# Two more early loads for the expert stage, and router logits that start on half of their input

## The chip, the cores and the metric

The kernel runs on one core of a Trainium2 chip. The metric is the device time of one execution in microseconds (us), the median of the runs shown. Its engines are TensorE (PE; PEld is its weight load), VectorE (DVE), ScalarE (ACT), GpSimd (POOL) and SyncE (SP), which issues most of the transfers; 16 DMA engines move the data.

## The reference

The computation is a first block (a mixer with Fourier mixing, neighbourhood attention and a short convolution, then a mixture of experts) and a second block of two layers (feed-forward, attention, feed-forward each), on 256 tokens of width 1024, all in float32. The part that the change touches is the mixture of experts:

```python
def hier_moe(t, w_rg, b_rg, w_re, b_re, w_gate, w_up, w_down):
    g_logits = (t @ w_rg + b_rg)                       # 4 groups
    g_idx = jnp.argmax(g_logits, axis=-1)
    e_logits = (t @ w_re + b_re).reshape(n_tok, 4, 8)  # 32 experts
    e_sel = take e_logits of the token's group
    top_v, top_i = lax.top_k(e_sel, 2)
    pair_w = softmax(g_logits)[g_idx] * softmax(top_v)
    combine = one_hot(expert ids) weighted by pair_w   # (tokens, 32)
    for e in range(32):
        he = jax.nn.silu(t @ w_gate[e]) * (t @ w_up[e])   # width 512
        y = y + combine[:, e:e + 1] * (he @ w_down[e])
```

Each expert has three matrices of 1024 x 512 or 512 x 1024, 2.1 MB each, and they must all be read from memory once: 32 x 6.3 MB = 201 MB.

## The kernel before

The stages follow one another: conditioning and mixer, router, experts, then the six stages of the second block. Every engine has its own program; they meet at semaphores.

*The experts.* A step takes two experts, so there are 16 steps. Tokens of an expert (at most 64) are gathered by matmuls with a one-hot matrix (`gather`, L1904), multiplied with gate and up (`gate_up`, L1930), turned (`turn`), multiplied with down (`down_product`, L1991; L1979 in the last step), and scattered back (`scatter`, L1952). One step needs 12 loads (`LOADS`) of 128 x 2048 float32, 1 MB each: m = 0 to 3 gate, 4 to 7 up, 8 to 11 down. `SLOTS` names their places: three in RAW, four in SPLIT, five in R. After each pair of slots is read, TensorE adds 2 to the semaphore `used`, and SP, which works through its loads strictly in order, waits in `step_loads` (L1746) until the step before has read slot m, and then loads it for the next step.

*The first loads.* The 12 loads of step 0 (L1751 to L1762) go out when their memory is free of the mixer's data: the first seven after attention's scores are done and `fb_full` has its last count, m = 7 after the last turn of attention weights (`pt_full`), and m = 8 to 11, which lie in R where `w_out` is, after the fourth output product (`y_done` 4, products L1673). After the router's logits are done (`router_read`: `lg_full` 4) two loads of step 1 go to places that serve only once, `MORE`: XT2, which held the turned x, and SLOT14. The rest of step 1, from m = 2, waits on `used`.

*The router.* x plus the mixer's output is turned by TensorE (`turn_x`, L1621), eight 128x128 pieces per tile of 128 tokens, four into each of two PSUM banks. For tile 0 ScalarE copies the two banks to XT2 (L2051), for tile 1 VectorE does (L2090), each copy adding 1 to `tm`. `router(t)` (L1627) then multiplies eight pieces of 128 rows with the 36 columns of router weights. Before `router(1)` TensorE waits for both copies (`tm` 2*KT+3). The chain that picks groups and experts (from L2095 on) runs on VectorE, some 30 small operations one after another; TensorE ranks the tokens (L2168 to L2172), VectorE makes the one-hot matrices (L1828), and the gather begins.

*Memory that the change touches.* XL holds the low halves of the turned x in the mixer; in the expert stage only its first 512 columns are used (`CMS`). HH and HL are buffers of the feed-forward stages, MR holds rows of the conditioning at the end of R, and the first 1280 columns of MASK the constants of the Fourier mixing. The feed-forward down products (L265) stream HH and HL.

Of the kernel before, what the change touches and what calls it, by code (L numbers as in the profile page):

```python
# [19 lines left out]
f32 = mybir.dt.float32  # L20
f32r = mybir.dt.float32r
# [3 lines left out]
KT = D // 128  # L25
T = 256
# [18 lines left out]
N_MASK = 1536  # L45
# [3 lines left out]
SR = 2048  # L49
# [1151 lines left out]
def first_mixer(nc, M, A, rope_act, rope_dve):  # L1201
# [302 lines left out]
    def pe():  # L1504
# [120 lines left out]
        def router(t):  # L1625
            for k in range(KT):
                mm = e.matmul(PS[:, 2 + t, 0:NL], M.XT2[:, k, 128 * t:128 * t + 128], M.WRS[:, k, :],  # L1627
                              start=k == 0, stop=k == KT - 1)
            mm.then_inc(M.moe.lg_full, 1)
# [63 lines left out]
        turn_x(1, (0, 1))  # L1693
        e.wait_ge(s.tm, 2 * KT + 3)
        router(1)
# [4 lines left out]
def experts(nc, M, A):  # L1700
# [12 lines left out]
    assert N_SLOTS == LOADS  # L1713
    MORE = [M.XT2.rearrange("p k t -> p (k t)"), M.SLOT14]
    NL = N_GROUPS + EXPERTS
# [17 lines left out]
    def passes(first, end):  # L1733
# [15 lines left out]
        def sync():  # L1749
            if first == 0:  # L1750
                for m in range(LOADS):  # L1751
# [3 lines left out]
                    if m == 3:  # L1755
                        sp.wait_ge(M.mix.fb_full, N_USES)
                    if m == 7:
                        sp.wait_ge(M.att.pt_full, 16)
                    if m == 8:
                        sp.wait_ge(M.mix.y_done, 4)  # L1760
                    load(0, m)
                M.router_read(sp)  # L1762
                for m in range(len(MORE)):
                    load(1, m, MORE[m], M.mix.w_first[m])
                step_loads(0, 1, 0, done=len(MORE))
# [142 lines left out]
        def w_loaded(i, odd, m):  # L1908

            start = isinstance(i, int) and i == 0  # L1910
            if m < len(MORE) and start and odd:
                e.wait_ge(M.mix.w_first[m], 32)
                return MORE[m]
# [268 lines left out]
def program(nc, A, out):  # L2182

    with ExitStack() as c:
        M = Names()

        def sb(name, shape, dtype=f32):
            return c.enter_context(nc.sbuf_tensor(name, shape, dtype))
# [14 lines left out]
        M.GC = sb("GC", [128, N_GC])  # L2203
        M.XH, M.XL = sb("XH", [128, KT, T], f32r), sb("XL", [128, KT, T], f32r)
        M.RAW = sb("RAW", [128, 2, SLOT])
        with nc.sbuf_tensor("SPLIT", [128, 4 * SLOT], f32) as M.SPLIT:
            pass
        M.HI, M.LO = sb("HI", [128, 2, SLOT], f32r), sb("LO", [128, 2, SLOT], f32r)
        M.R = sb("R", [128, 11776])
        M.MASK = sb("MASK", [128, N_MASK])  # L2210
# [7 lines left out]
        M.NM, M.SM, M.RC = ([stats[:, 4 * n + b:4 * n + b + 1] for b in range(4)] for n in range(3))  # L2218
        M.HH, M.HL = sb("HH", [128, 2, T], f32r), sb("HL", [128, 2, T], f32r)
        M.FLAG = sb("FLAG", [1, 1], i32)  # L2220
# [311 lines left out]
```

## Time and profile before

| | us |
|---|---|
| median of 3 runs | 1936.45 |
| lowest and highest of the runs | 1935.86, 1939.63 |
| the profiled execution, its own time | 1936.95 |
| its span, from the first to the last instruction | 1935.1 |
| busy: TensorE, VectorE, ScalarE, GpSimd | 1843.1, 883.8, 730.4, 107.6 |

Times within the trace count from the first instruction of the span; the profiled execution took 1.8 us more than its span. Busy shares are averages over stages with different limits: which wait ends last in a stage is what bounds it. "PEclk" or the fourth last column of a stretch is TensorE's granted clock as a share of full speed.

### The profile page before, as it was taken

The page shows a single profiled execution, that of the slowest core. Times are in us where ns is not written, and L with a number is a line of the kernel's source. Part 1 is how long each engine was busy: PE and PEld are TensorE (multiplying, and loading weights), DVE is VectorE, ACT ScalarE, POOL GpSimd, SP SyncE. Part 2 cuts the span into 40 slices and gives each one's busy share as a digit, 9 for nine tenths or more (in the row PEclk, how much of TensorE's full clock was granted, in tenths as well). Part 3 has the DMA queues.
Part 4 walks back from the last instruction along what each step waited for, and adds up shares of the span by engine and source line. Part 5 has one row for each costly group of instructions (what it writes and reads, how often), then busy time and mean ns, then how long its engine had stood idle before and what let it go on. Part 6 is the DMA issues. An engine that isn't in the chain of part 4 may idle for free.

```text
span 1935.1 us, 29860 instructions
## 1 busy us (share of the span) xinstructions
PE 1843.1 (95%) x11586; PEld 1423.9 (74%) x11586; DVE 883.8 (46%) x1274; ACT 730.4 (38%) x1168; POOL 107.6 (6%) x112
## 2 busy tenths in 40 slices
PE   5999899999999979999999999999999998899998
PEld 2876544434444359998899996899989997759998
DVE  4243322222122154455877773545555544635454
ACT  3353222212112144434555552444444443634433
POOL 1010000000000000001212210000000001200000
PEclk8999899999999989999999999999999998999999
DMA  9865499999999965666754542566466655026653
GB/s 375 302 239 202 164 415 420 421 422 422 422 423 422 421 203 174 195 177 165 218 150 116 149 108 65 148 179 194 130 197 194 181 172 208 1 72 189 193 177 107
DMA packets 317322, 441.92 MB, mean 228 GB/s; under 512 B 11846, under 2 KB 270406, under 8 KB 289350
## 3 DMA queue, kind: packets, MB, share of 16 engines
q1 hardware_dynamic: 314424, 431.59, 64.5%
q0 software_dynamic: 2560, 8.40, 1.3%
q10 hardware_dynamic: 272, 1.05, 0.2%
q8 instruction: 42, 0.69, 0.2%
q14 instruction: 24, 0.19, 0.0%
HBM read 439.95 MB, written 1.05 MB: 228 GB/s over the span
## 4 chain that ended last, share of the span: by engine, by line
PE 78%; DMA 13%; DVE 4%; ACT 2%; POOL 1%; issue 1%; SPq 0%; POOLq 0%; DVEq 0%; ACTq 0%
PE PS L255 26%; PE PS L265 12%; DMA R<-w_up 10%; PE PS L349 10%; PE PS L1930 6%; PE PS L1541 4%; PE PS L1991 3%; PE PS L1904 2%; PE PS L636 1%; PE PS L1673 1%; PE PS L1042 1%; PE PS L421 1%; DMA R<-w_ada 1%; DMA R<-w_down 1%; PE PS L495 1%
## 5 line engine op out<-in xcount | busy, mean ns | idle before, releaser
L255 PE MATMUL PS<-XH,HI 128*128 128x256 f32 x1408 | 401.8, 285 | 1.1 <-DVE XL L129 1.0
L255 PE MATMUL PS<-XL,HI 128*128 128x256 f32 x1408 | 400.6, 285 | 0.0
L255 PE MATMUL PS<-XH,LO 128*128 128x256 f32 x1408 | 400.4, 284 | 0.0
L255 PEld LDWEIGHTS PS<-XH,HI 128*128 128x128 f32 x1408 | 272.0, 193 | 6.5 <-issue 2.5
L255 PEld LDWEIGHTS PS<-XL,HI 128*128 128x128 f32 x1408 | 272.0, 193 | 3.8
L255 PEld LDWEIGHTS PS<-XH,LO 128*128 128x128 f32 x1408 | 272.0, 193 | 0.0
L189 DVE TENSOR_TENSOR LO<-RAW,HI 128x2048 fp32r<-128x2048 f32 x84 | 192.6, 2293 | 117.2 <-ACT HI L178 117.2
L198 ACT ACTIVATE HI<-RAW 128x1024 fp32r<-128x1024 f32 x88 | 93.8, 1065 | 293.6 <-PE PS L265 293.6
L222 DVE TENSOR_TENSOR LO<-RAW,HI 128x1024 fp32r<-128x1024 f32 x88 | 107.8, 1225 | 195.0 <-ACT HI L198 195.0
L1930 PE MATMUL PS<-SPLIT,ARENA 128*64 128x512 f32 x512 | 169.7, 594 | 10.9 <-DMA R<-w_up 10.9
L178 ACT ACTIVATE HI<-RAW 128x2048 fp32r<-128x2048 f32 x88 | 167.9, 1908 | 3.8 <-DMA RAW<-ffn_w_in 2.3
L265 PE MATMUL PS<-LO,HH 128*128 128x512 f32 x352 | 139.2, 395 | 0.0
L265 PE MATMUL PS<-HI,HL 128*128 128x512 f32 x352 | 139.1, 395 | 0.0
L265 PE MATMUL PS<-HI,HH 128*128 128x512 f32 x352 | 139.1, 395 | 0.0
L349 PE MATMUL PS<-HI,XL 128*128 128x384 f32 x384 | 135.0, 352 | 2.5 <-DVE LO L336 2.2
L349 PE MATMUL PS<-HI,XH 128*128 128x384 f32 x384 | 129.8, 338 | 0.0
L349 PE MATMUL PS<-LO,XH 128*128 128x384 f32 x384 | 129.5, 337 | 0.0
L1930 PEld LDWEIGHTS PS<-SPLIT,ARENA 128*64 128x64 f32 x512 | 53.7, 137 | 84.6 <-issue 60.3
L1930 PE MATMUL PS<-RAW,ARENA 128*64 128x512 f32 x368 | 109.1, 593 | 0.0
L1991 PE MATMUL PS<-R,ARENA 128*64 128x512 f32 x480 | 106.3, 595 | 0.1
L1835 DVE TENSOR_TENSOR ARENA<-ARENA,PS 128x512 f32<-128x512 f32 x16 | 17.3, 1083 | 195.0 <-ACT ARENA L1783 195.0
L1930 PEld LDWEIGHTS PS<-RAW,ARENA 128*64 128x64 f32 x368 | 34.7, 137 | 70.3 <-issue 70.2
(341 smaller groups left out, 2936.9 us busy)
## 6 DMA issues: line engine op xcount, KB each, us to landing
RAW<-ffn_w_in SPq DMA_DIRECT2D x176, 512.0 KB, 5.1
R<-w_down SPq DMA_DIRECT2D x64, 1024.0 KB, 17.4
SPLIT<-w_up SPq DMA_DIRECT2D x48, 1024.0 KB, 22.8
RAW<-w_gate SPq DMA_DIRECT2D x46, 1024.0 KB, 20.0
RAW<-ffn_w_out SPq DMA_DIRECT2D x88, 512.0 KB, 3.5
RAW<-a_w_in SPq DMA_DIRECT2D x69, 512.0 KB, 5.2
R<-w_ada SPq DMA_DIRECT2D x24, 1024.0 KB, 7.6
SPLIT<-w_gate SPq DMA_DIRECT2D x16, 1024.0 KB, 22.0
```

Of the source, the lines that this page charges most:

```text
L178: a.activation(M.HI[:, j, 0:2048], M.RAW[:, j, 0:2048], ACT.Copy).then_inc(s.gu_hi[j], 1)
L189: v.tensor_tensor(M.LO[:, j, 0:2048], M.RAW[:, j, 0:2048], M.HI[:, j, 0:2048].bitcast(f32), ALU.subtract).then_inc(s.gu_lo[j], 1)
L198: a.activation(dn(M.HI, j), dn(M.RAW, j), ACT.Copy).then_inc(s.dn_hi[j], 1)
L222: v.tensor_tensor(dn(M.LO, j), dn(M.RAW, j), dn(M.HI, j).bitcast(f32), ALU.subtract).then_inc(s.dn_lo[j], 1)
L255: m = e.matmul(GU[j][:, T * q:T * q + T], gu(w, j)[:, q, k, :], x[:, k, :], start=(k == 0 and n == 0), stop=(k == KT - 1 and n == 2))
L265: m = e.matmul(Y[:, 2 * t + q], h[:, j, 128 * t:128 * t + 128], dn(w, j)[:, 512 * q:512 * q + 512], start=first and n == 0, stop=last and ...
L349: m = e.matmul(FB[t][:, 0:AW], x[:, k, 128 * t:128 * t + 128], part(w, slot)[:, k].rearrange("p g n -> p (g n)"), start=(k == 0 and n == 0 ...
L421: return e.matmul(SCORES[h][t][:, g * w:(g + 1) * w], QT[64 * h:64 * h + 64, j, g, 128 * t:128 * t + 128], KTT[64 * h:64 * h + 64, j, g, 0 ...
L1541: mm = e.matmul(FB[n % 2][:, 256 * m:256 * m + 256], l, r, start=(k == 0 and q == 0), stop=(k == KT - 1 and q == 2))
L1904: m = e.matmul(PS[:, 4 + k // 4, 128 * (k % 4):128 * (k % 4) + 128], XN[:, t, 128 * k:128 * k + 128], M.OH[:, par, t], start=t == 0, stop= ...
L1930: mm = e.matmul((GB, UB)[m // 4][CAP * x:CAP * x + CAP], M.XG[:, k, CAP * x:CAP * x + CAP], w[x][:, 512 * kk:512 * kk + 512], start=k == 0 ...
L1991: mm = e.matmul(PS[CAP * x:CAP * x + CAP, 2 + q, :], M.HT[:, 128 * f + CAP * x:128 * f + CAP * x + CAP], w[x][:, at:at + 512], start=f == ...
```

## The change

Four things are different. (1) `MORE` has four places instead of two: columns 512 to 2560 of SPARE, which is one range over the neighbouring buffers XL, HH and HL, and columns 10240 to 12288 of R_MASK, which reaches over the end of R (where MR lies) into the first 512 columns of MASK. (2) The loads m = 2 and m = 3 of step 1 go there, the first ahead of load 7 of step 0, the second ahead of load 8, after waits for `gb_done` 4 (the four gate copies) and `rows_in` (small copies out of MR). They count on `x_in` and `c_in`, semaphores that the start of the kernel used. `step_loads` of step 1 then starts at m = 4. (3) HH and HL move from behind STATS to the place behind XL, so that buffers from RAW on lie 4 KB per partition further. (4) `router(1)` waits for the first copy before its first piece and for the second copy before its fifth.

```diff
         def router(t):
             for k in range(KT):
+                if t and k % 4 == 0:
+                    e.wait_ge(s.tm, 2 * KT + 2 + k // 4)
                 mm = e.matmul(PS[:, 2 + t, 0:NL], M.XT2[:, k, 128 * t:128 * t + 128], M.WRS[:, k, :],
                               start=k == 0, stop=k == KT - 1)
...
         turn_x(1, (0, 1))
-        e.wait_ge(s.tm, 2 * KT + 3)
         router(1)
...
-    MORE = [M.XT2.rearrange("p k t -> p (k t)"), M.SLOT14]
+    MORE = [M.XT2.rearrange("p k t -> p (k t)"), M.SLOT14, M.SPARE[:, 512:512 + SR], M.R_MASK[:, 5 * SR:6 * SR]]
+    MORE_IN = [M.mix.w_first[0], M.mix.w_first[1], M.mix.x_in, M.mix.c_in]
...
                     if m == 7:
+                        load(1, 2, MORE[2], MORE_IN[2])
                         sp.wait_ge(M.att.pt_full, 16)
                     if m == 8:
+                        sp.wait_ge(M.mix.gb_done, 4)
+                        sp.wait_ge(M.moe.rows_in, 16 * 12)
+                        load(1, 3, MORE[3], MORE_IN[3])
                         sp.wait_ge(M.mix.y_done, 4)
                     load(0, m)
                 M.router_read(sp)
-                for m in range(len(MORE)):
-                    load(1, m, MORE[m], M.mix.w_first[m])
+                for m in range(2):
+                    load(1, m, MORE[m], MORE_IN[m])
                 step_loads(0, 1, 0, done=len(MORE))
...
             if m < len(MORE) and start and odd:
-                e.wait_ge(M.mix.w_first[m], 32)
+                e.wait_ge(MORE_IN[m], 32)
                 return MORE[m]
...
-        M.XH, M.XL = sb("XH", [128, KT, T], f32r), sb("XL", [128, KT, T], f32r)
+        M.XH = sb("XH", [128, KT, T], f32r)
+        with nc.sbuf_tensor("SPARE", [128, 3072], f32) as M.SPARE:
+            pass
+        M.XL, M.HH, M.HL = sb("XL", [128, KT, T], f32r), sb("HH", [128, 2, T], f32r), sb("HL", [128, 2, T], f32r)
...
+        with nc.sbuf_tensor("R_MASK", [128, 11776 + N_MASK], f32) as M.R_MASK:
+            pass
         M.R = sb("R", [128, 11776])
         M.MASK = sb("MASK", [128, N_MASK])
...
-        M.HH, M.HL = sb("HH", [128, 2, T], f32r), sb("HL", [128, 2, T], f32r)
```

The order in which SP issues its loads, without the waits, around the first twelve loads of the experts (names are target and source), before:

```order
L1741 DMA SPLIT<-w_up 128x2048 x3
L1741 DMA R<-w_up 128x2048
L1741 DMA R<-w_down 128x2048 x4
L1741 DMA ARENA<-w_gate 128x2048 x2
L1741 DMA RAW<-w_gate 128x2048
L1741 DMA SPLIT<-w_gate 128x2048
L1741 DMA SPLIT<-w_up 128x2048 x3
```

and after the change:

```order
L1743 DMA SPLIT<-w_up 128x2048 x3
L1743 DMA SPARE<-w_gate 128x2048
L1743 DMA R<-w_up 128x2048
L1743 DMA R_MASK<-w_gate 128x2048
L1743 DMA R<-w_down 128x2048 x4
L1743 DMA ARENA<-w_gate 128x2048 x2
L1743 DMA SPLIT<-w_up 128x2048 x3
```

The gate loads m = 2 and 3 of step 1 no longer stand behind the ARENA pair in RAW and SPLIT, but ahead of the last up load and ahead of the down loads of step 0, in SPARE and R_MASK.

TensorE, from the router's logits of tile 1 to the ranking of the tokens, with the semaphores each waits for (m_tm counts VectorE's copies, e_sel the routing), before:

```order
L1627 MATMUL PS<-ARENA 128x36 [waits m_tm]
L1627 MATMUL PS<-ARENA 128x36 x7
L2168 MATMUL PS<-ARENA,MASK 128x32 [waits e_sel]
L2168 MATMUL PS<-ARENA,MASK 128x32
L2170 MATMUL PS<-ARENA 128x32
```

and after the change:

```order
L1629 MATMUL PS<-ARENA 128x36 [waits m_tm]
L1629 MATMUL PS<-ARENA 128x36 x3
L1629 MATMUL PS<-ARENA 128x36 [waits m_tm]
L1629 MATMUL PS<-ARENA 128x36 x3
L2174 MATMUL PS<-ARENA,MASK 128x32 [waits e_sel]
```

One wait ahead of eight products has become two, each ahead of four.

## Rows read from the trace of the kernel before

**Rows 1.** The page's chain that ended last, shares by engine and by line.

```profile
PE 78%; DMA 13%; DVE 4%; ACT 2%; POOL 1%; issue 1%; SPq 0%; POOLq 0%; DVEq 0%; ACTq 0%
PE PS L255 26%; PE PS L265 12%; DMA R<-w_up 10%; PE PS L349 10%; PE PS L1930 6%; PE PS L1541 4%; PE PS L1991 3%; PE PS L1904 2%; PE PS L636 1%; PE PS L1673 1%; PE PS L1042 1%; PE PS L421 1%; DMA R<-w_ada 1%; DMA R<-w_down 1%; PE PS L495 1%
```

**Rows 2.** Stretches: busy by engine, then granted clock, DMA share, GB/s.

```profile
253.00:673.00 420.00, 405.25 (x2102) 184.42 (x2098) 94.16 (x126) 82.50 (x197) 0.00 (x0) 1.00 1.01 421
```

**Rows 3.** The chain in order of time: start us, length us, what.

```profile
222.79 6.46 PE PS L1904 x32
...
243.13 3.77 PE PS L1904 x32
...
248.03 7.09 PE PS L1991 x32
255.11 13.74 PE PS L1930 x64
...
283.32 13.73 PE PS L1930 x64
...
410.40 24.48 DMA R<-w_up
...
662.41 20.98 DMA R<-w_down
```

**Rows 4.** TensorE's waits: total us, times, longest us.

```profile
PE PS L1930 <- DMA R<-w_up: 10.9, 9, 1.3
```

**Rows 5.** SP's timeline, 164 to 260 us: start us, us, line, loads.

```profile
164.19 1.48 SPq L1741 DMA_DIRECT2D SPLIT<-w_up  x3
...
207.87 2.00 SPq L1741 DMA_DIRECT2D R<-w_down  x4
215.05 1.10 SPq L1741 DMA_DIRECT2D ARENA<-w_gate  x2
236.31 0.33 SPq L1741 DMA_DIRECT2D RAW<-w_gate  x1
...
239.74 3.76 SPq L1741 DMA_DIRECT2D SPLIT<-w_up  x3
...
251.72 4.25 SPq L1741 DMA_DIRECT2D R<-w_down  x4
```

**Rows 6.** Stretches around the two restarts of the transfers.

```profile
225.00:230.00 5.00, 5.00 (x28) 4.40 (x28) 0.00 (x0) 2.21 (x7) 0.00 (x0) 0.66 0.00 2
...
237.00:252.50 15.50, 15.38 (x94) 8.20 (x92) 1.58 (x3) 4.76 (x13) 0.00 (x0) 1.00 1.00 399
...
237.00:238.50 1.50, 1.50 (x10) 0.53 (x8) 0.00 (x0) 0.00 (x0) 0.00 (x0) 1.00 0.87 153
252.50:254.50 2.00, 2.00 (x12) 0.59 (x10) 0.00 (x0) 0.00 (x0) 0.00 (x0) 1.00 0.83 234
```

**Rows 7.** Timeline around the router, 192 to 217 us.

```profile
193.06 1.08 ACT L1363 ACTIVATE ARENA<-PS 128x512 f32<-128x512 f32 x2 [8.13 <-PE PS L1683]
...
207.68 1.87 PE L1627 MATMUL PS<-ARENA 128*128 128x36 f32 x16
...
210.05 1.29 DVE L2090 COPY ARENA<-PS 128x512 f32<-128x512 f32 x2 [0.76 <-PE PS L1621]
...
211.40 3.63 PE L1627 MATMUL PS<-ARENA 128*128 128x36 f32 x16 [0.94 <-DVE ARENA L2090]
211.43 2.23 ACT L2054 ACTIVATE ARENA<-X,RS 128x1024 f32<-128x1024 f32 x1 [0.95 <-POOL RS L2076]
```

**Rows 8.** Stretches of 0.5 us in which the clock changes.

```profile
211.00:211.50 0.50, 0.10 (x1) 0.10 (x1) 0.34 (x2) 0.07 (x1) 0.40 (x1) 0.79 1.12 475
228.00:228.50 0.50, 0.50 (x5) 0.50 (x4) 0.00 (x0) 0.09 (x1) 0.00 (x0) 0.64 0.00 0
```

**Rows 9.** The page's costliest groups, the feed-forward down products.

```profile
L265 PE MATMUL PS<-LO,HH 128*128 128x512 f32 x352 | 139.2, 395 | 0.0
L265 PE MATMUL PS<-HI,HL 128*128 128x512 f32 x352 | 139.1, 395 | 0.0
```

## The prediction

> **What bounds the kernel now.** I first read the page's chain of waits [rows 1]: TensorE carries 78% of it and one kind of transfer, R<-w_up, 10.5%; that is the expert stage, and everything in the change lies just ahead of it or in its first two steps. The table of stretches says how full the transfer engines are there: 421 GB/s with a share of 1.01 from 253 to 673 us [rows 2]. One load of this stage is 128x2048 float32, 1.049 MB, so 2.49 us at that rate; a step needs 12 of them, 29.9 us. TensorE alone needs less: the first products of steps 1 and 2 start at 255.11 and 283.32, a step of 28.2 us [rows 3]. So the transfers lose nothing and gain nothing on TensorE for seven steps, then they fall behind, and from the load issued at 410.40, which lands about 434.9 [rows 3], TensorE waits: 9 waits of 1.2 us on average for R<-w_up, 10.9 us in all [rows 4]. The end of the stage is the end of a transfer: the last w_down is issued at 662.41 and lands at 683.39, and the last down product can only follow [rows 3]. What moves the end of the kernel is therefore the point from which the transfer stream runs without a hole, and how many loads are still to come at that point.
>
> Where is that point? SP's own timeline [rows 5] gives it. The two loads of step 1 into ARENA are issued at 215.05 and the engines run empty: 2 GB/s in the 5 us from 225 [rows 6]. Then SP waits for TensorE to finish with slots: a pair of gate loads at 236.31, the up loads from 239.74, the down loads from 251.72. The fine stretches [rows 6] show the two restarts: only 153 GB/s on average from 237.0 to 238.5, and again 234 from 252.5 to 254.5. After that no hole. So the last hole is at the four down loads of step 1: they wait until TensorE has done the first half of the down product of step 0, which began at 248.03. Both holes together are over at 254.5.
>
> **The sixteen slots.** Two gate loads of step 1 leave the row behind the first `used` wait and go ahead, one into SPARE at 165.7 (behind the up loads issued at 164.19), one into R_MASK after the gates are copied. The loads to RAW and SPLIT that stood behind the ARENA pair go; the down loads keep their place behind the up loads, and their wait.
>
> Moved forward, the two cost nothing: SPARE lengthens by 2.49 us a burst that no one waits for (step 0 reads none of it before its first product), and SP stands idle until 207.87 anyway. R_MASK needs the fourth gate copy, done at 194.14 (the two copies of 1.08 us start at 193.06 [rows 7]); the down loads queued behind it wait for the fourth output product until 207.87 [rows 5]. Cover: 13.7 us. If that cover went, the down loads would slide, but step 0 reads them only at 248.03.
>
> What they save: before, six loads (15 us) were to be moved between the first restart and the down loads; now there are four, starting 3.43 us later (239.74 instead of 236.31). The first restart showed data 0.7 us after the issue at 236.31, and lost about another 0.9 us to its slow beginning (153 instead of 421 GB/s for 1.5 us) [rows 5, 6]. The four end at 239.74 + 0.7 + 0.9 + 4 x 2.49 = 251.3. The down loads still may not be issued before 251.72. So the two loads were paid for in a stretch that would otherwise stand empty, and 5 us of transfers turn into 3.4 us of a later start and a wider hole ahead of the down loads. What follows, the down loads and everything in the loop, is the same list of loads from the same release. MORE slots serve once; from step 2 on the waits are as before.
>
> A small remainder: at 251.72 the old tail and the new start overlap. Six loads are 6.29 MB; 399 GB/s over 15.5 us [rows 6] is 6.18 MB by 252.5, so 0.11 MB is old in what follows. From 252.5 to 254.5, at 234 GB/s, 0.47 MB moved, so 0.36 MB new by 2.78 us after issue. The fresh restart delivered 0.23 MB by 238.5, 2.19 us after its issue, and at 421 GB/s would have 0.48 MB at 2.78 us. Difference 0.12 MB, 0.28 us. Bounds: 0, if a restart is what it is whatever the tail, and 0.6 us, twice what I read. I take 0.28.
>
> **The router.** TensorE waits for the second copy of the turned x before it starts the logits of tile 1; now it starts at the first. One wait of eight products became two waits of four. The two copies start at 210.05 and take 1.29 us together; the products started at 211.40 and took 3.63 us [rows 7]. The start moves by one copy, about 0.64 us, to 210.76; the first four take half of 3.63, until 212.6, and the second copy is ready at 211.36, so the second wait costs nothing. The logits end 0.64 us earlier. Everything to the first expert product hangs on them by single steps: the chain goes through VectorE, TensorE and VectorE again, and the gather starts at 222.79 [rows 3]. ScalarE's 2.23 us scaling ends at 213.66 [rows 7], ahead of its next use, and so hides nothing. This 0.64 us goes through to 251.72, hence to the whole stream.
>
> The clock bears on it. The granted clock was 1.00 until about 211.3 (0.79 in the half microsecond from 211.0), then 0.50, which is 1.2 GHz, and came back at about 228.36 (0.64 in the one from 228.0) [rows 8]. The 32 gathers took 6.46 us at the low level and 3.77 in the next step [rows 3]. If the return stays at 228.36, 0.64 us more of the gather runs at half speed and 0.32 us is lost again, leaving some 0.32. If it moves along with the work, all 0.64 stays. Over many executions I expect the second as the mean and take 0.64, with 0.32 as the low end. The Trainium skill, TensorE: Matmul & The Clock Gate, Part 1, says that activity opens the gate and that the moment depends on where the kernel's work happens to fall; by that rule the return need not follow the gather in a single execution, which would give 1935.8 instead of 1935.5 there; the one return in this trace can't tell the two.
>
> **Sum.** 0.64 + 0.28 = 0.92 us less. From the profiled execution, 1936.95 (span 1935.1 and 1.8 around it), this gives 1936.0; that execution is 0.5 above the median of the runs, 1936.45, from which it gives 1935.5. I predict 1935.5. Bounds of the terms: 0.32 + 0 = 0.3 and 0.64 + 0.6 = 1.2, or 1935.2 to 1936.1. The three runs shown spread over 3.8 us, so I call 0.2%, 3.9 us, what a measurement of this kernel tells from no change.
>
> **Rivals.**
> *The slots pay in full.* If the stream at 251.72 had a backlog, two loads fewer are 2 x 2.49 = 4.97 us, and the 10.9 us of waits for R<-w_up and the last landing all shift: 0.64 + 4.97 gives 1930.8. For it: the share of 1.01 and the waits [rows 2, 4]. Against: the dip at 252.5 to 254.5 [rows 6], which is a stream with nothing queued. A weaker form is one in which the loads are slower than I count and the six still have a tail where the down loads could start; by the 2.49 us of a load that tail is 0.3 us. The Trainium skill, DMA: Bandwidth & Descriptors, Where 436 GB/s comes from, has the HBM side bind such loads at about 358 GB/s; as an estimate from that page a load would take 2.93 us, the six would run 1.9 us past the down loads' start and the change would win about that much more, 1933.6. The row says 421 GB/s, so I don't follow it.
> *The clock holds.* TensorE was quiet for 0.94 us before the logits [rows 7] and will be for 0.3. If it then keeps the high level, the logits take 1.87 us as those of tile 0 did [rows 7]: they end at 210.76 + 1.87 = 212.63 instead of 215.03, 2.4 us earlier. With the gather from 220.4 fully at the low level (2 x 3.77 = 7.54 us, ends 227.9 instead of 229.25, and 0.4 us of products at half speed behind it) and the clock back at 228.36, 1.1 of these stay; if the return moves too, all 2.4. With 0.28: 1933.8 to 1935.1. If the clock also held through the routing, the gather gives 6.46 - 3.77 = 2.7 more, 1931.1; but nothing but VectorE works from 215.03 almost until the gather at 222.79, and a quiet TensorE is against it.
> *Slower: HH and HL in another place.* They move next to XL. The down products of the feed-forward stages stream them: 1056 matmuls of 395 ns, 417 us on the path [rows 9]. If operands there were read more slowly by 5 ns (1.3%), it would cost 5.3 us: 1940.8. It decides from (3.87 + 0.92) / 1056 = 4.5 ns on. Against it: products with HH and with HL, two places, take the same 395 ns [rows 9], so place seems not to matter.
> *It doesn't do what it says:* if SP did not reach the SPARE load before the waits, nothing would differ; the order in which SP issues them, shown with the change, excludes this.
>
> **How the numbers follow.** Forecast 0.72. Slots in full 0.08, faster. The form with slower loads 0.03. Clock holds 0.11, of which 0.03 faster by over 0.2%. HH and HL 0.06, slower. So faster 0.11, same 0.83, slower 0.06. The forecast's own range, with the spread of medians of three, is 1934.2 to 1937.3; to leave out no more than 2 in 10, and since the unknown clock and the runs' spread of 3.8 us weigh on both sides, I give 1932.3 to 1938.2.
>
> **What would show it.** SP should issue the first load behind a `used` wait at about 239.1 and the down loads at about 251.1, and between them the engines should stand idle for some 1 to 2 us before the down loads; had the slots paid, there would be no such dip. The logits of tile 1 should start about 0.35 us after the turn ends, and the first gather at about 222.15. The first wait for R<-w_up should stay in the same step (near 435), and the last landing move from 683.4 to about 682.5. The forecast is wrong if the last landing moves by over 2 us, if the clock falls later than the logits of tile 1, or if the 395 ns of the feed-forward down products change.

## The result: 1931.5 us beside 1937.9, faster by 0.32%

In runs side by side on one chip the kernel after took 1931.5 us in the median (1928.58 to 1934.08, 7 runs), the kernel before 1937.9 (1935.77 to 1940.52, 7 runs). The ratio is 0.9968, with a 95% interval of 0.9957 to 0.9980. The forecast, 1935.5 and most likely no difference that can be told, was wrong: the time lies below its range, which ended at 1932.3, and the gain is beyond 0.2%. The slots and the router moved what the working said they would, by small amounts. Most of the gain came from the part that was rated at nothing, the new place of HH and HL.

The profiled execution of the kernel after took 1931.2 us (span 1929.4, against 1935.1). Its chain of waits, shares by engine and line, against [rows 1]:

```profile
PE 79%; DMA 12%; DVE 4%; ACT 2%; POOL 1%; issue 1%; SPq 0%; POOLq 0%; DVEq 0%; ACTq 0%
```

It says almost nothing: a change of 0.3% doesn't show in shares. The order of issue and the holes do. SP's timeline of the kernel after, against [rows 5]; columns are start, length, line, loads:

```profile
167.28 0.45 SPq L1743 DMA_DIRECT2D SPARE<-w_gate  x1
...
195.83 0.33 SPq L1743 DMA_DIRECT2D R_MASK<-w_gate  x1
209.53 2.10 SPq L1743 DMA_DIRECT2D R<-w_down  x4
214.46 0.80 SPq L1743 DMA_DIRECT2D ARENA<-w_gate  x2
238.88 3.76 SPq L1743 DMA_DIRECT2D SPLIT<-w_up  x3
...
250.86 4.24 SPq L1743 DMA_DIRECT2D R<-w_down  x4
```

Stretches of half a microsecond ahead of and behind that last issue, against [rows 6]; the last column is GB/s:

```profile
250.00:250.50 0.50, 0.50 (x4) 0.14 (x2) 0.00 (x0) 0.00 (x0) 0.00 (x0) 1.00 0.63 262
250.50:251.00 0.50, 0.50 (x4) 0.14 (x2) 0.00 (x0) 0.00 (x0) 0.00 (x0) 1.00 0.16 66
251.00:251.50 0.50, 0.50 (x4) 0.14 (x2) 0.00 (x0) 0.00 (x0) 0.00 (x0) 1.00 0.04 16
251.50:252.00 0.50, 0.50 (x6) 0.21 (x4) 0.00 (x0) 0.00 (x0) 0.00 (x0) 1.00 1.00 180
...
253.00:673.00 420.00, 404.92 (x2102) 184.39 (x2100) 94.13 (x126) 82.63 (x197) 0.00 (x0) 1.00 1.01 422
```

The restart is at 238.88 (239.1 was forecast), the down loads at 250.86 (251.1), and ahead of them stands the hole that was foretold, 66 and then 16 GB/s. In the kernel before the transfers were busy at that time:

```profile
250.50:251.00 0.50, 0.50 (x4) 0.14 (x2) 0.00 (x0) 0.00 (x0) 0.00 (x0) 1.00 1.10 459
251.00:251.50 0.50, 0.50 (x4) 0.14 (x2) 0.00 (x0) 0.00 (x0) 0.00 (x0) 1.00 0.90 377
```

The two loads went out earlier, and the time they left free is spent idle.

The chain in order of time in the kernel after, against [rows 3]; start, length, what:

```profile
222.20 6.19 PE PS L1910 x32
228.39 13.88 PE PS L1936 x64
...
254.25 13.74 PE PS L1936 x64
...
661.22 20.97 DMA R<-w_down
...
682.43 7.10 PE PS L1985 x32
...
712.90 6.01 PE PS L255 x48
721.66 5.75 PE PS L255 x48
```

TensorE's waits for the up loads, against [rows 4]; total, times, longest:

```profile
PE PS L1936 <- DMA R<-w_up: 10.5, 8, 1.3
```

The waits are what they were. The first expert product starts 0.86 us earlier than before (229.25, the end of the first gather in [rows 3]); the last down load lands at 682.19 instead of 683.39, 1.2 us earlier. That this is close to the 0.92 us of the forecast is partly luck, for the 0.86 us is the difference of two larger numbers. TensorE's turn of tile 1, which started in the kernel before at

```profile
209.38 1.07 PE L1621 MATMUL PS<-ID,X 128*128 128x128 f32 x8
```

starts at 211.03 now, 1.65 us later, and from its start to the first expert product it takes 17.36 us instead of 19.87. The later turn can't be put down to the two loads: a version without them (`after_two_slots` below) has it at 211.30, and over the twenty profiles of this document it lies between 207.03 and 211.78.

Yet the span is 5.7 us shorter. So 4.5 us were won behind the experts, where only addresses had changed. The page's groups name the place, against [rows 9]; the numbers behind the bar are busy us and ns of one:

```profile
L265 PE MATMUL PS<-HI,HH 128*128 128x512 f32 x352 | 138.0, 392 | 0.0
L265 PE MATMUL PS<-LO,HH 128*128 128x512 f32 x352 | 138.0, 392 | 0.0
L265 PE MATMUL PS<-HI,HL 128*128 128x512 f32 x352 | 136.9, 389 | 0.0
```

The down products of the feed-forward stages take 392 and 389 ns instead of 395. Matmuls overlap, so the chain is the better measure: a chunk of 12 takes 2.75 us there instead of 2.80, and 88 chunks by 0.05 us are 4.4 us.

One correction to the text ahead: it says that these products stream HH and HL. In the code they are the operand that is loaded into the array (columns of `h`), and HI and LO are the one that streams. In the gate and up products (L255) it is HI and LO that are loaded, and XH and XL stream.

### The profile page after: what moved, and what is told of

Same layout as the page of the kernel before. It is cut to its first block, busy times and chain, and to the rows that moved or that the text cites. A ratio compares the mean times of both kernels' runs of the same rounds, so it can differ in the third digit from the quotient of the medians.

```text
span 1929.4 us, 29861 instructions
## 1 busy us (share of the span) xinstructions
PE 1836.0 (95%) x11586; PEld 1421.8 (74%) x11586; DVE 883.5 (46%) x1274; ACT 730.6 (38%) x1168; POOL 108.1 (6%) x112
## 3 DMA queue, kind: packets, MB, share of 16 engines
q0 software_dynamic: 2560, 8.40, 1.3%
## 4 chain that ended last, share of the span: by engine, by line
PE 79%; DMA 12%; DVE 4%; ACT 2%; POOL 1%; issue 1%; SPq 0%; POOLq 0%; DVEq 0%; ACTq 0%
PE PS L255 26%; PE PS L265 12%; PE PS L349 10%; DMA R<-w_up 9%; PE PS L1936 7%; PE PS L1541 4%; PE PS L1997 3%; PE PS L1910 2%; PE PS L636 1%; PE PS L1675 1%; PE PS L1042 1%; PE PS L421 1%; DMA R<-w_ada 1%; DMA R<-w_down 1%; PE PS L1177 1%
## 5 line engine op out<-in xcount | busy, mean ns | idle before, releaser
L255 PE MATMUL PS<-XH,HI 128*128 128x256 f32 x1408 | 400.3, 284 | 2.6 <-DVE XL L129 1.6
L255 PE MATMUL PS<-XL,HI 128*128 128x256 f32 x1408 | 399.5, 284 | 0.0
L255 PE MATMUL PS<-XH,LO 128*128 128x256 f32 x1408 | 399.4, 284 | 0.0
L255 PEld LDWEIGHTS PS<-XH,HI 128*128 128x128 f32 x1408 | 271.1, 193 | 7.3 <-issue 2.8
L255 PEld LDWEIGHTS PS<-XL,HI 128*128 128x128 f32 x1408 | 271.2, 193 | 3.1
L255 PEld LDWEIGHTS PS<-XH,LO 128*128 128x128 f32 x1408 | 271.1, 193 | 0.0
```

The lines of the kernel that those rows point to most:

```text
L255: m = e.matmul(GU[j][:, T * q:T * q + T], gu(w, j)[:, q, k, :], x[:, k, :], start=(k == 0 and n == 0), stop=(k == KT - 1 and n == 2))
```

## The experiments

### Which part of the change carries the gain?

`layout_only` is the kernel before with the new declarations alone:

```diff
-        M.XH, M.XL = sb("XH", ...), sb("XL", ...)
+        M.XH = sb("XH", ...)
+        M.XL, M.HH, M.HL = sb("XL", ...), sb("HH", ...), sb("HL", ...)
```

> The kernel before with one edit: HH and HL lie behind XL, as in the changed kernel; no new slots, the old router. Theory A (where HH and HL start): the feed-forward down products go from 396 to 389 ns and the whole is 4.4 us faster, near 1933.5 where before is 1937.9. Theory S (the slots and the router made the gain, the move of the buffers is neutral): 396 ns stay and the time is that of before, within 1 us.

Measured: 1932.18 us against 1937.57 (ratio 0.9976, interval 0.9966 to 0.9986), products at 389 to 392 ns. Most of the gain, with none of the slots and the old router; 4.4 us had been expected, and the medians are 5.4 apart.

`align_only` leaves HH and HL where they were, but allocates FLAG (4 bytes, padded to 32) ahead of them instead of behind, so that they start 32 bytes later:

```diff
-        M.HH, M.HL = sb("HH", ...), sb("HL", ...)
         M.FLAG = sb("FLAG", [1, 1], i32)
+        M.HH, M.HL = sb("HH", ...), sb("HL", ...)
```

> The kernel before with FLAG allocated ahead of HH and HL instead of behind them: HH starts 32 bytes later (byte 175040 of a partition, a multiple of 64, instead of 175008, which is 32 above one), and nothing else moves. Theory A1 (the start of HH against a multiple of 64 bytes): down products at 389 ns, 4.4 us faster, as layout_only. Theory A2 (the neighbourhood of XL, or the shift of RAW, HI and LO by 4 KB that came with it): 396 ns and no gain. Theory S: no gain.

Measured: 1932.19 us (0.9973, 0.9963 to 0.9983). From its page:

```profile
L265 PE MATMUL PS<-HI,HH 128*128 128x512 f32 x352 | 138.0, 392 | 0.0
L265 PE MATMUL PS<-LO,HH 128*128 128x512 f32 x352 | 138.0, 392 | 0.0
L265 PE MATMUL PS<-HI,HL 128*128 128x512 f32 x352 | 136.9, 389 | 0.0
```

The same figures from a move of 32 bytes. So it isn't the neighbourhood of XL. In the kernel before HH starts at byte 175008 of a partition, 32 above a multiple of 64, here at 175040, and in the kernel after at 41920, both multiples of 64. But the 32 bytes change a second thing as well: counted within 256 bytes, HI started 32 bytes behind HH and now starts at the same place. These two runs can't tell which of the two counts; the table below bears on it.

`router_only` is the kernel before with the two waits of four products:

```diff
+                if t and k % 4 == 0:
+                    e.wait_ge(s.tm, 2 * KT + 2 + k // 4)
...
-        e.wait_ge(s.tm, 2 * KT + 3)
```

> The kernel before with only the router's two waits in place of one. By my prediction's term: 0.64 us faster, the logits of tile 1 start 0.35 us after the turn. If the clock also stays up during these logits as in the profile of the changed kernel (1.98 us instead of 3.63), up to 2.3 us faster. The down products stay at 396 ns.

`after_old_router` is the kernel after with these three lines taken back:

> The changed kernel with the old single wait ahead of the logits of tile 1; slots and buffers of the change. By my term 0.64 us slower, 1932.1, up to 2.3 us slower if the held clock in the logits is typical of the new router alone.

`after_two_slots` is the kernel after with `MORE` cut to its two old places and the two loads back behind `used`:

```diff
-    MORE = [..., M.SLOT14, M.SPARE[:, 512:512 + SR], M.R_MASK[:, 5 * SR:6 * SR]]
+    MORE = [..., M.SLOT14]
...
                     if m == 7:
-                        load(1, 2, MORE[2], MORE_IN[2])
                         sp.wait_ge(M.att.pt_full, 16)
                     if m == 8:
-                        sp.wait_ge(M.mix.gb_done, 4)
-                        sp.wait_ge(M.moe.rows_in, 16 * 12)
-                        load(1, 3, MORE[3], MORE_IN[3])
                         sp.wait_ge(M.mix.y_done, 4)
```

> The changed kernel with two early slots as before (XT2 and SLOT14); m = 2 and 3 of step 1 go to RAW and SPLIT behind their used waits; the buffers and the router are those of the change. By my prediction's term for the slots: 0.3 us slower than the changed kernel (1931.8), with the last w_down landing 0.3 us later against the first expert product. By the rival that the slots pay in full: 5 us slower, 1936.5.

Measured: 1935.66 us for the router alone (0.9993, 0.9984 to 1.0002), 1930.56 without it (0.9969, 0.9957 to 0.9981), 1932.9 with two slots (0.9976, 0.9966 to 0.9986). The times don't tell either part from nothing; the second is even nominally on the wrong side of the 1931.5. The traces do tell. With two slots the stage from the first expert product to the last landing takes 454.45 us (228.85 to 683.30), with four 453.80: 0.65 us for the slots; against the kernel before, 454.14, it is 0.34. Over the nine profiles in which the slots can be compared (loads at the pace of the kernel before, no other early loads) those with two have 454.14 to 454.49 and those with four 453.80 to 453.94: no overlap, 0.4 us between the means. The working had 0.28, with bounds of 0 and 0.6.

Of the router, the timelines of the two kernels from the turn (L1621) to the logits (L1629 or L1627). The kernel after, against [rows 7]:

```profile
211.03 1.07 PE L1621 MATMUL PS<-ID,X 128*128 128x128 f32 x8
211.71 1.29 DVE L2096 COPY ARENA<-PS 128x512 f32<-128x512 f32 x2 [0.76 <-PE PS L1621]
...
212.45 1.98 PE L1629 MATMUL PS<-ARENA 128*128 128x36 f32 x16 [0.35 <-DVE ARENA L2096]
```

The kernel after with the old wait:

```profile
210.68 1.07 PE L1621 MATMUL PS<-ID,X 128*128 128x128 f32 x8
...
212.70 3.63 PE L1627 MATMUL PS<-ARENA 128*128 128x36 f32 x16 [0.94 <-DVE ARENA L2095]
```

The logits begin 1.42 us after the turn's start instead of 2.02, 0.60 earlier (0.64 was forecast). And they take 1.98 us instead of 3.63, because the granted clock, 1.00 in this stretch, did not fall to 0.50 under them: it fell at about 217. In all fourteen profiles with the new waits, those of the versions below among them, the logits take 1.97 or 1.98; of the six with the old wait two have 3.63 (before, `after_old_router`), two 3.20 and 3.09 (`before_ahead`, `before_256`) and two 1.98 (`align_only`, `layout_only`). So the rival "the clock holds" came true, as a better chance of something that the old wait had some of the time. From the turn's start to the gather's end it is 18.52 us in the mean of the six profiles with the old wait and 17.22 in that of the fourteen with the new, 1.3 us less. That 0.6 of this is the earlier start is not shown: in the two profiles where the clock held under the old wait the same stretch took 17.37, only 0.15 more than the mean with the new waits, which itself goes from 16.47 to 17.81. The gather takes 5.32 to 6.64 us in these, and most of that difference lies there.

### Could the slots have paid?

The forecast was that the hole ahead of the down loads eats what the slots save. `after_ahead` tries to use that hole: SP issues the first four loads of step 2 as soon as step 0 has read their slots, ahead of step 1's up and down loads.

```diff
+                for m in range(len(MORE)):
+                    sp.wait_ge(s.used, m + 1)
+                    load(2, m)
                 step_loads(0, 1, 0, done=len(MORE))
+                step_loads(1, 0, 0, done=len(MORE))
+                step_loads(1, 1, 0)
...
-                with sp.Fori(0 if r else 1, PAIR_STEPS // 2) as i:
+                with sp.Fori(0 if r else 2, PAIR_STEPS // 2) as i:
```

> The changed kernel, and the four loads m = 0 to 3 of step 2 are issued into RAW and SPLIT as soon as step 0 has read those slots, ahead of the up loads of step 1. My theory of the stage (the sixteen slots give nothing since the down loads of step 1 still wait for TensorE, and the early loads only widen a hole): with the hole filled the stream is 4 loads ahead less about 1.1 us, 8.8 us, and the 10.5 us of waits for R<-w_up shrink to under 3: 1922.5 to 1924 where the changed kernel is 1931.5. Rival (the stage is not bound by the start of the stream, or the early loads delay the up loads of step 1): within 1.5 us of the changed kernel, or slower.

`before_ahead` does the same with the two loads that the two old places allow:

> The kernel before (14 early loads, old buffers, old router), and m = 0 and 1 of step 2 issued as soon as step 0 has read those slots. after_ahead gained 3.4 us and not 8.8. Theory F (each load waits for its slot's release; the down loads of step 2 were only 2.3 us behind theirs before, so nothing ahead of them can give more than 2.3): two loads ahead are enough to reach that floor, 2.3 us faster than before, 1935.3, and the fine stretches show a hole of about 1 us before the down loads of step 2. Rival (gain proportional to the loads moved ahead, half of after_ahead's): 1.7 us, with no hole there.

Measured: `after_ahead` 1928.14 us (0.9948, 0.9935 to 0.9961), 3.4 less than the kernel after, where 8.8 had been expected, and the waits for w_up are 9.1 us, not under 3. `before_ahead` 1938.08 us (1.0001, 0.9992 to 1.0011), no gain. Stretches of `after_ahead`, later than the hole that was filled:

```profile
263.50:267.00 3.50, 3.50 (x20) 1.28 (x18) 0.00 (x0) 0.00 (x0) 0.00 (x0) 1.00 0.37 94
276.00:280.00 4.00, 4.00 (x20) 1.29 (x18) 0.92 (x3) 0.00 (x0) 0.00 (x0) 1.00 0.15 64
```

In the kernel after the second stretch has 422 GB/s. The hole has moved to step 2's down loads, which wait until step 1's down products have read their slots. A load can't be ahead by more than the slots allow. In the traces the time from the first expert product to the landing of the up load near 642 us is 412.47 us with four loads early, 412.55 with two, against 414.37 and 414.02 in the kernels before and after: with two or four the stage meets the same floor. So of the 3.4 us of `after_ahead` the traces show 1.6 in this stage; the rest, and why `before_ahead` has 1.8 us in its trace and none in its time, stays open.

### How does a start address set a price?

The first attempt to put a price on the 32 bytes inside the kernel after (8 columns between XL and HH, 8 behind HL; in every version with pads the end of ARENA, the last buffer, is also 8 to 80 columns shorter) gave the opposite of what was expected:

```diff
         M.XL = sb("XL", ...)
+        sb("PAD0", [128, 8])
         M.HH, M.HL = sb("HH", ...), sb("HL", ...)
+        sb("PAD1", [128, 8])
```

> The changed kernel with 8 unused columns (32 bytes) between XL and HH and 8 behind HL: HH and HL start 32 bytes above a multiple of 64, RAW, HI, LO and R stay on multiples of 64 (64 bytes further), HH and HL are still behind XL. If only the start of HH and HL counts: the down products are back at 395 or 396 ns and the kernel loses 4.4 us, near 1936 where the changed kernel is 1931.5. If the neighbourhood or the region counts: 389 ns and no loss.

Measured: 1916.17 us (0.9890, 0.9874 to 0.9905). The down products did go back to 395 ns and 2.80 us per chunk, as expected. But the 64 bytes had also moved RAW, HI, LO, R and ARENA to multiples of 256, and two things nobody had asked about became faster. The chain in the kernel after, in the loop of the experts:

```profile
557.27 25.50 DMA R<-w_up
587.10 25.49 DMA R<-w_up
```

and in `all_256`, the kernel after with 64 bytes ahead of XH, where all nine large buffers start at multiples of 256:

```profile
580.99 25.11 DMA R<-w_up
610.43 25.11 DMA R<-w_up
```

Twelve loads take 29.44 us instead of 29.83; the stretch from 268 to 658 us has 427 GB/s instead of 422. The second thing is the gate and up products, 5.66 us per chunk of 48 instead of 5.75. Four kernels ask about the loads; each differs in the width of the pad ahead of XH (16 columns, 48 columns; `best` adds the early loads, `before_256` puts the pad and the FLAG line into the kernel before):

```diff
+        sb("PAD0", [128, 16])
         M.XH = sb("XH", [128, KT, T], f32r)
```

> The changed kernel with 16 unused columns (64 bytes) ahead of XH, so that XH, XL, HH, HL, RAW, HI, LO, R and ARENA all start on a multiple of 256 bytes (in the changed kernel they stand at 64 or 192 above one). after_off_32 was unexpectedly 15 us faster than the changed kernel although its HH stood 32 off; there RAW, HI, LO, R and ARENA were on multiples of 256. Theory G (TensorE's reads of HI and LO and the DMA's writes to RAW and R go by the start of the operand): here the gate and up products of a feed-forward chunk stay at 5.66 us (5.75 in the changed kernel), a step of twelve loads at 29.44 us (29.82), and the down products return to 2.75 us from 2.79: 1912, some 4 us under after_off_32. Rival (the gain of after_off_32 came from the pads' side effects, the neighbours or the arena's place alone): not under 1916.

> As all_256 but with 192 bytes ahead of XH: all these buffers start 128 bytes above a multiple of 256. If TensorE wants multiples of 128 and the DMA multiples of 256: chunks of 5.66 us, and 29.82 us for twelve loads, 1917. If both want 256: 5.75 and 29.82, the changed kernel's 1931.5. If both want only 128: as all_256, 1912.

> all_256 together with after_ahead's four loads of step 2 issued at the release of their slots. With twelve loads in 29.44 us the stream falls behind TensorE by 1.2 us a step instead of 1.6; the early loads still reach the floor given by the release of the down slots of step 2, about 1.9 us: 1910, about 2 us under all_256. If the floor is gone with the faster loads: no more than 0.5 us.

> The kernel before, with only the starts mended: 64 bytes ahead of XH, FLAG ahead of HH; 14 early loads, the old router, the old order. If the starts are what the time goes by and the slots and the router give 0.3 and 0.6 to 2 us as in my prediction: 1913 to 1914.5, so 24 us under the kernel before. If the change's slots and router matter more once the starts are right: over 3 us above all_256.

Measured: `all_256` 1928.22 us (0.9939, 0.9925 to 0.9953); `all_128_off` 1931.67 (0.9964, 0.9952 to 0.9976) with twelve loads in 29.84; `best` 1923.95 (0.9926, 0.9912 to 0.9939); `before_256` 1924.05 (0.9924, 0.9911 to 0.9938). So 128 bytes off a multiple of 256 cost as much as 192 off. The Trainium skill, DMA: Bandwidth & Descriptors, How a descriptor splits into AXI transactions, says of what a transfer reads that, where it doesn't start at a multiple of 256 bytes, the first piece begins at the multiple below it and carries bytes that nobody uses. Here it is the target that lies off, and the traces show a price of the same direction: 29.83 us against 29.44, 1.3%, for the twelve loads of a step; that it has this reason no run shows. `before_256` shows that the kernel before, with 14 slots and its old router, gains as much from starts alone (ratio 0.9924) as `best` with the slots, the router and the early loads (0.9926). It is even 4 us below `all_256`, though the two intervals overlap; why is open. The four had been expected at 1912 (`all_256`), 1931.5 if loads and products both want 256 (`all_128_off`), 1910 (`best`) and 1913 to 1914.5 (`before_256`); only the second came out. In the others the gate and up products were back at 5.75 us. A multiple of 256 everywhere is not what made them fast.

What was left was the distance between the two operands of a product. Four kernels: `off_32_again` is `after_off_32` once more; `x_192`, `weights_192` and `x_64` have pads of a and b columns ahead of XH and behind HL (0 and 16; 16 and 48; 32 and 48):

```diff
+        sb("PAD0", [128, a])
         M.XH = sb("XH", [128, KT, T], f32r)
...
         M.XL, M.HH, M.HL = ...
+        sb("PAD1", [128, b])
```

> The kernel after with HH and HL 32 bytes off a multiple of 64 and the weight tiles, R and ARENA on multiples of 256 bytes, once more as it was: 1916.2 us then, with chunks of 48 gate and up products of 5.66 us instead of 5.75. If that came from the starts, theories P and Q below, it comes again: 1916, 5.66. Theory Z (it belonged to that chip or that hour): about 1932 minus the 4 us of the faster loads, 1928, and 5.75.

> The kernel after with 64 bytes between HL and RAW alone: XH, XL, HH stay 192 bytes above a multiple of 256, RAW, HI, LO, R and ARENA come to stand on one. Theory P (the gate and up products are faster where XH and XL, the operand that streams, stand at another offset within 256 bytes than HI and LO, the one that is loaded into the array): chunks of 48 at 5.66 us, products of the down part at 389 ns, twelve loads in 29.44, so 1916.2 less the 4.4 us of the down products, about 1912. Theory Q (it hangs on HH and HL at 32): chunks at 5.75, about 1928 as with all starts on multiples of 256. Theory Z: 1928.

> The kernel after with 64 bytes ahead of XH and 192 behind HL: XH, XL, HH on multiples of 256, RAW, HI, LO, R and ARENA 192 above one, as they were. The offset between the two operands is the same as in the run beside it, the other way round, and the loads are the slow ones. Theory P: chunks of 48 at 5.66 us although twelve loads take 29.82; 88 chunks by 0.09 us would be 8 us, so about 1924. Theory Q and Z: 5.75, about 1931.5 as the kernel after. A theory P' (only weights on multiples of 256 with XH elsewhere) 5.75, 1931.5 as well.

> The kernel after with 128 bytes ahead of XH and 192 behind HL: XH, XL, HH 64 above a multiple of 256, RAW, HI, LO, R and ARENA on one. Theory P and P': any offset but the same one will do: chunks at 5.66, about 1912. If only 192 does it (or 128 within 256 counts otherwise): 5.75 and about 1928. Theory Q: 5.75, 1928.

Measured: `off_32_again` 1915.89 us (0.9883, 0.9869 to 0.9897), so it comes again. `x_192` 1898.73 (0.9800, 0.9779 to 0.9822), 13 us below the lowest expectation. `weights_192` 1925.85 (0.9935, 0.9921 to 0.9948), `x_64` 1921.03 (0.9909, 0.9895 to 0.9923), where 1924 and 1912 had been expected. `x_64` has the gate and up chunks and the loads that were foretold, but its down products take 2.80 us. That is worth 4.4 us of the 9 it missed by, and it has the paces of `off_32_again` and is 5 us slower: the paces of these products and loads are not the whole of the time.

The chain of `off_32_again`:

```profile
805.76 5.66 PE PS L255 x48
811.42 2.80 PE PS L265 x12
```

and of `x_192`:

```profile
805.70 5.47 PE PS L255 x48
811.17 2.75 PE PS L265 x12
```

Two more runs. `h_0` has the 16 columns between XL and HH instead of behind HL; `x_192_ahead` is `x_192` with the early loads.

> The kernel after with the 64 bytes between XL and HH instead of behind HL: XH and XL 192 above a multiple of 256, HH, HL, RAW, HI, LO, R and ARENA on one. Theory D (only the distance of the two operands that a product reads counts, HI from XH for gate and up): the distance is that of x_192, so chunks of 48 at 5.47 us, and about 1899; HH's 32 bytes off a multiple of 64 then carried over to the chunks in the version of 1916. Theory E (the gate and up products also need HH at a distance of 64 from HI, through the down products that run ahead of them): chunks at 5.66 and about 1912.

> The kernel after with 64 bytes between HL and RAW (1898.7 us) and with the first four of step 2's expert loads issued as soon as step 0 has read their slots. The earlier issue was worth 3.4 us in the kernel after and 4.3 us with all starts on multiples of 256; if the two things add, 1895. If the faster products leave the experts' stage bound by the same transfers, they add; if the early loads cost what the starts give, 1898 or more.

Measured: `h_0` 1910.09 us (0.9862, 0.9844 to 0.9880), `x_192_ahead` 1899.23 (0.9812, 0.9792 to 0.9832). All together, with the distances (start of HI less start of XH or HH, within 256 bytes) from the addresses in the built programs, and the chunks and loads from the chains. The last column has medians from several chips; the kernel before took 1936.1 to 1938.7 beside them:

```
               HI-XH  HI-HH   48 of L255  12 of L265  12 loads    us
before            0     32       5.75        2.80       29.82    1937.9
after             0      0       5.75        2.75       29.83    1931.5
all_128_off       0      0       5.75        2.75       29.84    1931.7
all_256           0      0       5.75        2.75       29.44    1928.2
weights_192     192    192       5.65        2.80       29.83    1925.9
x_64            192    192       5.65        2.80       29.43    1921.0
off_32_again     64     32       5.66        2.80       29.43    1915.9
h_0              64      0       5.65        2.72       29.44    1910.1
x_192            64     64       5.47        2.75       29.44    1898.7
```

The gate and up products are slowest where both operands start at the same place within 256 bytes, whichever place that is (0, 128 or 192), in all thirteen profiles of this kind; they are faster at either other distance tried. `weights_192` and `x_64` have the same distances and different absolute places, and the same 5.65 and 2.80: so the distance counts, not the place. This much the runs show.

The down products fit the same account. In `weights_192` and `x_64` HH starts at a multiple of 64, and yet they are as slow as in the kernel before; the page of `weights_192`:

```profile
L265 PE MATMUL PS<-HI,HL 128*128 128x512 f32 x352 | 139.0, 395 | 0.0
L265 PE MATMUL PS<-HI,HH 128*128 128x512 f32 x352 | 138.9, 395 | 0.0
```

So a multiple of 64 is not enough. By the distance of HI from HH they take 2.80 us at 32 and 192 and 2.75 at 0 and 64, with `h_0` at 2.72 as the one exception. No run separates the distance of 32 from a start 32 above a multiple of 64.

What they don't settle is why `off_32_again`, `h_0` and `x_192`, with XH, XL, HI and LO at the very same addresses, have 5.66, 5.65 and 5.47. Theory D, only the distance of XH counts, had `h_0` at about 1899 and 5.47; it came out at 1910 and 5.65. Theory E, HH's distance counts too, is not clean either, because of `x_192_ahead`, whose addresses are those of `x_192`. Its chain at the end of one feed-forward stage and in the next:

```profile
1352.29 5.65 PE PS L255 x48
1357.94 2.77 PE PS L265 x12
1360.71 5.65 PE PS L255 x48
...
1420.32 5.47 PE PS L255 x48
1425.79 2.75 PE PS L265 x12
1428.53 5.47 PE PS L255 x48
```

One program, the same instructions on the same addresses, and two rhythms. In this profile the second of the four feed-forward stages runs at 5.65 from its first to its last chunk, the others at 5.47; in the profile of `x_192` all four run at 5.47. A stage seems to fall into one of two rhythms at its start and to keep it. The price of one stage is 22 x 0.2 = 4.4 us. That would also account for much of the wide spread of `x_192`, whose five runs lie from 1894.70 to 1906.59 (only that of 1898.73 was profiled). And it says where the gain of the early loads went in the profiled execution of `x_192_ahead`: its last down load lands at 650.51 + 20.46 = 670.97 and the last down products start at 671.22, in `x_192` at 675.79, some 4.6 us later; the stage in the slower rhythm gives 4.4 of these back. Whether HH's distance decides the rhythm or only its odds is open. By the profiles it is 0 of 12 stages at 5.47 (`after_off_32`, `off_32_again`, `h_0`) against 7 of 8. The times of the executions point the same way: all thirteen of those three versions lie between 1907.31 and 1917.43, all ten of `x_192` and `x_192_ahead` between 1894.70 and 1906.59.

`x_192` is the fastest version found, 2.0% below the kernel before. Its median is 32.8 us below that of the kernel after, its span 32.5. By the two chains: the last down products start at 675.79 instead of 682.43, 6.6 us earlier (1.6 of them already at the first expert product); behind them 88 chunks by 0.28 us make 24.6 of the remaining 25.9.

## Why the prediction was wrong

By its own steps:

- *The slots*, 0.28 us with a hole ahead of the down loads: right. The hole is there, at 250.5 to 251.5, and the stage is shorter by 0.34 us, 0.4 over nine profiles. The rival in which they pay in full fell by it.
- *The router*, 0.64 us: the start moved by 0.60. The clock, taken as falling under the logits as before, did not fall in any profile with the new waits. The rival that said so had a chance of 0.11; it named 1.1 to 2.4 us for the held clock and the earlier start together, and the profiles have 1.3 in the mean. Where the clock held with the old wait too, the new waits are worth 0.15, nearer to the low end of the term, 0.32, than to the 0.64 that was taken.
- *What is late next*, the same transfers to the same end: right. The landing itself, 682.19 against "about 682.5", is in part luck: a turn that started 1.65 us later, which nothing in the working foresaw, offset most of a router stretch that was 2.51 us shorter.
- *The loads against TensorE*: "lose nothing and gain nothing for seven steps" is not what the numbers beside it say. At 29.9 us for twelve loads and 28.2 for a step the loads fall behind by 1.7 us a step from the first, and use up a lead until TensorE waits. The forecast does not hang on it.
- *The form with slower loads*: its 1.9 us does not come out of its own terms. Six loads of 2.93 us would have ended at 236.31 + 0.7 + 0.9 + 17.6 = 255.5, 3.8 us past 251.72. No run shows such a load.
- *HH and HL in another place*: this step failed. The prediction had it as a rival on the slower side only, priced it at so many ns times 1056 products and let it go with "products with HH and with HL, two places, take the same 395 ns, so place seems not to matter". The two places were no two samples. HL starts 2048 bytes after HH, so both stood 32 bytes above a multiple of 64 and at the same distance from HI within 256 bytes; the argument compared a thing with itself. And the main sum bounded this edit by nothing at all, though the same multiplication works downwards: 5 ns less on each of 1056 products was 5.3 us, more than all else in the change together. The runs put it at 0.05 us per chunk of 12, 4.4 us; `align_only` alone, 32 bytes, made the median 5.4 us shorter.
- *The bound for being wrong*: the prediction said that it would be wrong if the 395 ns changed. They did, and it was.

That the kernel came out faster is thus explained in size too: 1.2 us up to the last landing and 4.4 behind it, against 5.7 of span. The medians differ by 6.4, with some us of spread in each.

## What to carry to other kernels

A declaration that moves is an edit with a price for every instruction that reads what moved, and of every buffer allocated behind it. Write down the start addresses of before and after, take the two operands that the longest loop reads together, and bound the term from both sides by its count. Where a kernel is bound by matmuls of which each brings its own 128 loaded columns, try pads of 64 bytes between the streaming and the loaded operand before any scheduling is touched: in this kernel one pad of 64 bytes was worth five times as much as the change, part of it through faster loads. Two equal rows are evidence only if the two cases differ in the quantity in question.

## What the runs showed of the hardware that was not expected

- Twelve products of 512 columns took 2.80 us where the operand that streams starts 32 or 192 bytes behind the loaded one within 256 bytes (before, `weights_192`, `x_64`), and 2.75 at 0 and 64 (`layout_only`, `align_only`, `x_192`); `h_0`, at 0, has 2.72.
- A product of 256 columns behind a load of 128 columns took 119.8 ns (5.75 / 48) with both operands at the same place within 256 bytes and 117.7 or 114.0 ns at a distance. The Trainium skill, TensorE: Matmul & The Clock Gate, Step-by-step: what each phase is for, says that the two operands have read ports of their own, so that a load takes no bandwidth from the running product; a pace that depends on the distance of the two starts does not look like two reads that never meet, though no run here shows what they meet in.
- At one and the same set of addresses the 22 chunks of a whole stage ran at 5.65 or at 5.47 us each.
- Loads into buffers at multiples of 256 bytes ran at 427 GB/s, into those 128 or 192 bytes above one at 421 or 422.
